# Spatial gating with 32-column stationary tiles and a feature-major result

### Which function is being tuned?

```python
z = rmsnorm(x, g_pre) @ w_in
u, v, ga, xb, gb, q, gc = jnp.split(z, cuts, axis=-1)
vn = rmsnorm(v.reshape(n, t, 4, 96), g_v)              # by head
ws = jnp.where(tril(128, 128), w_s, 0)                 # (head, i, j)
mixed = jnp.einsum('hij,ncjhd->ncihd', ws, chunks(vn)) + b_s.T[:, :, None]
out_a = u * mixed * silu(ga)
# out_b: convolution and RG-LRU scan, * silu(gb); out_c: attention, * silu(gc)
o = jnp.concatenate([out_a, out_b, out_c], axis=-1) @ w_out
y = x + rmsnorm(o, g_post)
```

### What does the change do?

The stationary operand of a spatial product is now 32 features of one head of one chunk of `v_tok`, the moving operand the head's 128x128 weights. Four heads write the four 32-partition strips of a PSUM bank, so the result is feature-major in the order (j, head, r), with 96 features of a head as 3 times 32. The columns of v, ga and u in `w_in` and the first 384 rows of `w_out` are put in this order on the host; ACT's two evictions of the transposed v write it back to (head, j, r). The bias becomes a table `b_rows` with one row for each partition's head, loaded by four more DMAs. The 27 transposes go; the 8 sample rows are brought feature-major by 12 small products with columns of the identity. The multiplication into the gate reads SBUF instead of PSUM.

```diff
-SPATIAL_BANKS = (6, 7, 4, 5, 3, 4, 6, 7)
+SPATIAL_BANKS = (6, 7, 5, 6, 7, 4)
+SAMPLE_BANK = 6
...
+                    sp.wait_ge(conv_stored, 48)
+                    sp.wait_ge(conv_done, 3)
+                    for h in range(AH):
+                        sp.dma_start(b_rows[32 * h:32 * h + 32, :], d["b_rows"][h].partition_broadcast(32)).then_inc(tables_in, 16)
...
-                    if 7 <= n <= 10:
-                        pe.wait_ge(mix_done, n - 4)
+                    if n in (8, 10):
+                        pe.wait_ge(mix_done, 3 if n == 8 else 6)
...
             def spatial(i):
-                c0, h = i // AH * 4, i % AH
-                pe.wait_ge(vn_done, i // AH + 1)
+                half, j = i // 3, i % 3
+                pe.wait_ge(vn_done, half + 1)
...
-                pe.matmul(ps[:, SPATIAL_BANKS[i], 0:AW].rearrange("p (c n) -> p c n", c=4), wsT[:, h, :],
-                          v_tok[:, c0:c0 + 4, h * AD:(h + 1) * AD], start=True, stop=True).then_inc(sp_done, 1)
+                for c in range(4):
+                    for h in range(AH):
+                        at = h * AD + 32 * j
+                        last = pe.matmul(ps[32 * h:32 * h + 32, SPATIAL_BANKS[i], c * P:(c + 1) * P],
+                                         v_tok[:, 4 * half + c, at:at + 32], wsT[:, h, :], start=True, stop=True)
+                last.then_inc(sp_done, 1)
...
             for g in range(NG):
                 gemm(15 + (g + 1) // 3, (g + 1) % 3, 1 - (g + 1) // 3)
-                for c in range(3 * g, 3 * g + 3):
...
-                    for j in range(3):
-                        last = pe.transpose(ps[:, MIX_BANKS[c % 3], j * P:(j + 1) * P],
-                                            v_tok[:, c, j * P:(j + 1) * P], ident[:, :])
-                    last.then_inc(mT_done, 1)
+            pe.wait_ge(mix_done, 7)
+            for j in range(3):
+                for h in range(AH):
+                    at = h * AD + 32 * j
+                    last = pe.matmul(ps[32 * h:32 * h + 32, SAMPLE_BANK, j * NS:(j + 1) * NS],
+                                     v_tok[:, NCH, at:at + 32], ident[:, P - NS:P], start=True, stop=True)
+            last.then_inc(mT_done, 1)
...
-                    act.activation(v_tok[:, c, :], ps[:, 6 + c % 2, 0:AW], ACT.Copy).then_inc(vt_used, 1)
+                    act.activation(head_tiles(v_tok[:, c, :]), tile_heads(ps[:, 6 + c % 2, 0:AW]),
+                                   ACT.Copy).then_inc(vt_used, 1)
...
             def mixed(i):
...
+                dve.tensor_tensor(by_head(v_tok[:, 4 * half:4 * half + 4, :], j),
+                                  ps[:, SPATIAL_BANKS[i], :].rearrange("p (c h r) -> p c h r", c=4, h=AH),
+                                  b_rows.rearrange("p (h r) -> p h r", h=AH).unsqueeze(1).broadcast_to([P, 4, AH, 32]),
+                                  ALU.add).then_inc(mix_done, 1)
...
+            def times_a(i):
+                half, j = i // 3, i % 3
+                out = mixT[:, j, 512 * half:512 * half + 512].rearrange("p (c h r) -> p c h r", c=4, h=AH)
+                dve.wait_ge(mix_done, i + 1)
+                dve.tensor_tensor(out, by_head(v_tok[:, 4 * half:4 * half + 4, :], j), out, ALU.mult).then_inc(a_done, 1)
```

More of the change, by code:

```diff
@@ L62 @@
 for _name, _n in (("g_pre", 8), ("g_mem", 8), ("w_conv", 12), ("b_conv", 3), ("b_a", 3), ("b_x", 3),
-                  ("lam", 3), ("st_conv", 72), ("st_h", 24), ("b_s", 4), ("g_post", 8)):
+                  ("lam", 3), ("st_conv", 72), ("st_h", 24), ("g_post", 8)):
     PAR[_name] = _at
@@ L69 @@
 FIRST_PARTS = (slice(6, 8), slice(3, 5), slice(0, 2), slice(2, 6, 3))
-MIX_BANKS = (6, 7, 4)
-SPATIAL_BANKS = (6, 7, 4, 5, 3, 4, 6, 7)
+SPATIAL_BANKS = (6, 7, 5, 6, 7, 4)
+SAMPLE_BANK = 6
 NPLAIN = 2
@@ L207, in build, with by_head, tile_heads, head_tiles @@
         v_tok = zf[:, TT:TT + 9 * AW].rearrange("p (c n) -> p c n", c=9)
+        b_rows = zf[:, TT + 9 * AW + 12:TT + 9 * AW + 12 + P]
+        def by_head(t, j):
+            return t.rearrange("p c (h j r) -> p c h j r", h=AH, j=3)[:, :, :, j, :]
+        def tile_heads(t):
+            return t.rearrange("p (j h r) -> p j h r", j=3, h=AH)
+        def head_tiles(t):
+            return t.rearrange("p (h j r) -> p j h r", j=3, h=AH)
         v_sq = probsT[:, 0:2 * AW].rearrange("p (c n) -> p c n", c=2)
@@ L518, in _ @@
             sp.wait_ge(scan_done, 4)
-            sp.wait_ge(mT_done, 9)
-            sp.wait_ge(a_done, 9)
+            sp.wait_ge(mT_done, 1)
+            sp.wait_ge(a_done, 7)
             def load_wo(n):
@@ L868, in spatial @@
             def spatial(i):
-                c0, h = i // AH * 4, i % AH
-                pe.wait_ge(vn_done, i // AH + 1)
+                half, j = i // 3, i % 3
+                pe.wait_ge(vn_done, half + 1)
                 if i < 2:
                     pe.wait_ge(vt_used, 9)
-                elif i < 4:
+                elif i == 2:
                     pe.wait_ge(gate_used, 6)
-                elif i < 6:
-                    pe.wait_ge(gate_used, i + 3)
-                else:
-                    pe.wait_ge(mix_done, i - 5)
-                pe.matmul(ps[:, SPATIAL_BANKS[i], 0:AW].rearrange("p (c n) -> p c n", c=4), wsT[:, h, :],
-                          v_tok[:, c0:c0 + 4, h * AD:(h + 1) * AD], start=True, stop=True).then_inc(sp_done, 1)
+                elif i < 5:
+                    pe.wait_ge(mix_done, i - 2)
+                else:
+                    pe.wait_ge(gate_used, 8)
+                for c in range(4):
[4 more added lines that the diff above has]
+                last.then_inc(sp_done, 1)
             pe.wait_ge(const_set, 6)
@@ L886, in _ @@
                 if q % 2 == 0:
-                    for i in range(2 * q, 2 * q + 4):
+                    for i in range(3 * (q // 2), 3 * (q // 2) + 3):
                         spatial(i)
@@ L893, in _ @@
                 gemm(15 + (g + 1) // 3, (g + 1) % 3, 1 - (g + 1) // 3)
-                for c in range(3 * g, 3 * g + 3):
[L895 to L899, removed]
-                    for j in range(3):
-                        last = pe.transpose(ps[:, MIX_BANKS[c % 3], j * P:(j + 1) * P],
-                                            v_tok[:, c, j * P:(j + 1) * P], ident[:, :])
-                    last.then_inc(mT_done, 1)
+            pe.wait_ge(mix_done, 7)
[5 more added lines that the diff above has]
+            last.then_inc(mT_done, 1)
             for g in range(1, NG):
                 gemm(16, g, 0)
-                pe.wait_ge(a_done, 9)
+                pe.wait_ge(a_done, 7)
                 gates(2, g - 1)
@@ L1266, in _ @@
                         act.wait_ge(vsum_done, c - 1)
-                    act.activation(v_sq[:, c % 2, :], ps[:, 6 + c % 2, 0:AW], ACT.Square).then_inc(vsq_done, 1)
+                    act.activation(head_tiles(v_sq[:, c % 2, :]), tile_heads(ps[:, 6 + c % 2, 0:AW]),
+                                   ACT.Square).then_inc(vsq_done, 1)
                     if c in (2, 5):
                         act.wait_ge(ga_done, c // 2)
-                    act.activation(v_tok[:, c, :], ps[:, 6 + c % 2, 0:AW], ACT.Copy).then_inc(vt_used, 1)
+                    act.activation(head_tiles(v_tok[:, c, :]), tile_heads(ps[:, 6 + c % 2, 0:AW]),
+                                   ACT.Copy).then_inc(vt_used, 1)
                 if g == 0:
@@ L1297, in _ @@
             split_tile(17)
-            act.wait_ge(mT_done, 9)
+            act.wait_ge(a_done, 3)
             for g in range(NG):
@@ L1584, in _ @@
             low_w(13, 1)
-            pool.wait_ge(tables_in, 32)
+            pool.wait_ge(tables_in, 96)
             pool.affine_select(out=wsT[:, :, :], in_=wsT[:, :, :], compare_op=ALU.is_ge, fill=0.0, base=0,
@@ L1983, in mixed @@
             def mixed(i):
-                c0, h = i // AH * 4, i % AH
+                half, j = i // 3, i % 3
                 dve.wait_ge(sp_done, i + 1)
-                dve.tensor_tensor(v_tok[:, c0:c0 + 4, h * AD:(h + 1) * AD],
-                                  ps[:, SPATIAL_BANKS[i], 0:AW].rearrange("p (c n) -> p c n", c=4),
-                                  pc("b_s", h, 1).unsqueeze(2).broadcast_to([P, 4, AD]), ALU.add).then_inc(mix_done, 1)
+                dve.tensor_tensor(by_head(v_tok[:, 4 * half:4 * half + 4, :], j),
+                                  ps[:, SPATIAL_BANKS[i], :].rearrange("p (c h r) -> p c h r", c=4, h=AH),
+                                  b_rows.rearrange("p (h r) -> p h r", h=AH).unsqueeze(1).broadcast_to([P, 4, AH, 32]),
+                                  ALU.add).then_inc(mix_done, 1)
             def mixed_samples():
@@ L2005, in _ @@
             evac(13, 1, zT[:, 8, grp(1)])
-            dve.wait_ge(tables_in, 32)
+            dve.wait_ge(tables_in, 96)
             times_factor(0)
@@ L2015, in _ @@
             mixed(2)
-            mixed(3)
             times_factor(1)
@@ L2020, in _, with samples_a @@
             evac(14, 1, zT[:, 9, grp(1)])
+            mixed(3)
```

(43 more changed lines are left out.)

### What did one profiled run look like?

The page is one execution under the profiler, slowest core; times in us unless marked ns, Lnnn a source line. Parts: engine busy times, 40 slices in busy tenths (PEclk is TensorE's granted clock), DMA queues, the critical chain, the costliest instruction groups (busy, mean ns, idle before and its releaser), DMA issues. The chain is left out here.

```text
span 370.1 us, 6203 instructions
## 1 busy us (share of the span) xinstructions
PE 362.2 (98%) x2406; PEld 338.3 (91%) x2406; DVE 288.7 (78%) x398; ACT 222.9 (60%) x407; POOL 146.0 (39%) x110
## 2 busy tenths in 40 slices
PE   8999999999999999999999999999999999999993
PEld 7999889999999999999999899999998889988883
DVE  4997988736658676656657999796499999779986
ACT  6986965876446446448859914954949228370522
POOL 1030074478658428843394064401551763000000
PEclk9999999999999999999999999999999999999999
DMA  7998235511310333325410101703204023030353
GB/s 273 408 401 287 67 107 123 160 68 58 113 58 2 115 121 108 125 78 199 135 57 10 50 0 60 278 8 118 110 2 170 2 83 147 2 117 0 111 204 144
DMA packets 21181, 43.28 MB, mean 117 GB/s; under 512 B 4600, under 2 KB 8992, under 8 KB 20896
## 3 DMA queue, kind: packets, MB, share of 16 engines
q1 hardware_dynamic: 21008, 42.81, 34.0%
q10 hardware_dynamic: 144, 0.08, 0.1%
HBM read 38.01 MB, written 4.87 MB: 116 GB/s over the span
## 5 line engine op out<-in xcount | busy, mean ns | idle before, releaser
L575 PE MATMUL ps<-x_hi,w_hi 128*128 128x344 f32 x258 | 83.4, 323 | 0.0
L575 PE MATMUL ps<-x_hi,w_lo 128*128 128x344 f32 x258 | 82.4, 319 | 0.0
L575 PE MATMUL ps<-x_lo,w_hi 128*128 128x344 f32 x258 | 82.4, 319 | 0.0
L1476 POOL TENSOR_TENSOR w_lo<-w_stage,w_hi 128x1024 fp32r<-128x1024 f32 x9 | 24.8, 2759 | 77.5 <-ACT w_hi L1033 63.6
L575 PEld LDWEIGHTS ps<-x_hi,w_hi 128*128 128x128 f32 x258 | 48.5, 188 | 0.6 <-issue 0.4
L575 PEld LDWEIGHTS ps<-x_lo,w_hi 128*128 128x128 f32 x258 | 48.4, 188 | 0.2
L575 PEld LDWEIGHTS ps<-x_hi,w_lo 128*128 128x128 f32 x258 | 48.5, 188 | 0.0
L698 PE MATMUL ps<-x_hi,w_hi 128*128 128x258 f32 x128 | 36.8, 288 | 0.0
L698 PE MATMUL ps<-x_hi,w_lo 128*128 128x258 f32 x128 | 36.2, 283 | 0.0
L698 PE MATMUL ps<-x_lo,w_hi 128*128 128x258 f32 x128 | 36.2, 283 | 0.0
L698 PEld LDWEIGHTS ps<-x_hi,w_hi 128*128 128x128 f32 x128 | 24.3, 190 | 0.0
(11 more groups left out here) (394 smaller groups left out, 1098.0 us busy)
## 6 DMA issues: line engine op xcount, KB each, us to landing
w_stage<-in_w_tiles SPq DMA_DIRECT2D x9, 512.0 KB, 3.4
mixT<-in_xT SPq DMA_DIRECT2D x8, 516.0 KB, 8.5
w_stage<-in_w_tiles SPq DMA_DIRECT2D x16, 256.0 KB, 3.2
x_ring<-in_x_all SPq DMA_DIRECT2D x6, 512.0 KB, 4.2
o_y<-zT SPq DMA_DIRECT2D x5, 512.0 KB, 2.9
zT<-in_w_mem SPq DMA_DIRECT2D x4, 512.0 KB, 12.1
cache<-in_kc SPq DMA_DIRECT2D x8, 256.0 KB, 3.0
cache<-in_vcT SPq DMA_DIRECT2D x8, 256.0 KB, 3.2
```

Source lines behind the costliest of these rows:

```text
L575: last = pe.matmul(ps[:, bank, 0:GN], w[:, slot, wk], xx[:, k, cols], start=(x == 0 and n == 0), stop=(x == KT - 1 and n == 2))
L1476: pool.tensor_tensor(w_lo[:, slot, :], w_stage[:, slot, :], w_hi[:, slot, :].bitcast(F), ALU.subtract).then_inc(wlo_done, 1)
```

### How fast was the old version?

| | before |
|---|---|
| median of three runs | 372.14 us (371.9 to 373.16) |
| profiled execution, its own time | 371.84 us |
| its span | 370.1 us |
| mean granted TensorE clock | 0.999 |
| PE busy | 362.2 us, 98% |
| DVE busy | 288.7 us, 78% |
| ACT busy | 222.9 us, 60% |
| POOL busy | 146.0 us, 39% |

### What happened to the run time?

New time over old: 0.9941, so faster.

| | before | after |
|---|---|---|
| median time | 372.5 us (371.9 to 373.16, 4 runs) | 370.1 us (369.98 to 371.09, 4 runs) |
| ratio, 95% interval | 1 | 0.9941 [0.9924, 0.9957] |
| profiled execution, its own time | 371.84 us | 371.09 us |
| its span | 370.1 us | 369.3 us |
| mean granted TensorE clock | 0.999 | 0.996 |

The kernel became faster by about 0.6%, or 2.2 us, where 2.7 us more was forecast. The profiled execution of after was the slowest of its four, and that of before, at 371.84 us, was faster than any of its own four, so the two spans differ by less than the medians.

What follows compares the result with a forecast made beforehand. The prediction took TensorE to bound the kernel: 11.4 us added (10.6 and 0.8) less 8.5 us removed gives 2.9 us more, a little off for vanished waits. Likeliest 374.8 us, range 370.3 to 378.6.

Steps and rivals of the forecast that it cites:

- What bounds the kernel: Whole kernel: TensorE bounds it, busy 362.2 us of a 370.1 us span, so its work goes into time almost one for one.
- What is removed: Old spatial products, 5.1 us for both halves, and 27 transposes, three times 1.14 us: together 8.5 us less on TensorE.
- The step that failed: New spatial products: only two records run at once, so 192 records at 0.055 us each add 10.6 us.
- The evidence for that step: Rows of 128x64 tiles before the change: 16 records of 256 columns take 1.95 us, so two run at once.
- the hold-up: New spatial products: a product's two passes follow each other on one tile, and the second delays the next tile's first.
- The 24 small records for the sample rows: Tiny TensorE records added for the sample rows, put at about 0.8 us.
- The waits: New waits on mix_done and a_done are met in time; a little taken off for waits that vanish with the transposes.
- The other side: New spatial products: all four tiles overlap, 192 records take about 6 us, kernel 1.7 us sooner, about 370.4 us; faster 0.20.

### Why was the prediction wrong?

The prediction forecast 374.8 us, slower than before, and the kernel went from 372.5 to 370.1 us. It became faster because the 27 transposes, 3.0 us of TensorE's time, are gone, while the products that make them needless cost only 1.3 us more than the old ones. The main cause of that low price is that all four column tiles of TensorE work at once. The new spatial products come in two halves of 48 products, or 96 records, as each product takes two passes: the records of a half take 2.56 us in steps, 27 ns each, where the prediction had 55 ns each. In the trace they start in fours, 7 ns apart, one four every 109 ns. The proof is in runs that change the order of the same products: with 24 records in a row on one tile the half took 9.18 us and the kernel 384.07 us, with two tiles in turn 4.76 us and 375.28 us, with four in turn 2.56 us and 370.1 us. A full-width record of the same 128 columns takes 112 ns, and a quarter of that is 28.

- **What bounds the kernel** was right. TensorE is 98% busy in both profiles, and the kernel's time followed the length of the spatial products in every run that changed it: with 3.36 us more in each half (8 records in a row on one tile) it rose by 6.6 us, with 6.62 us more in each by 13.5 us.
- **What is removed** was slightly too much: 8.5 us was forecast and 8.1 us measured. The spatial products were right at 2.57 us a half. The transposes were put at 1.14 us a group, which holds the tail of the last one; between two projection products a group takes 0.99 us. With the 27 transposes put back, unread, the kernel took 373.55 us, 2.99 us more than without them.
- **The step that failed** is the price of what is added. The prediction took it that the two passes of a product follow each other on one tile and that the second holds up the first pass of the next tile, so that no more than two run at once. The runs show that it does not hold it up. Work for another tile starts while work is still queued on the busy one: in every order that stays on a tile, the next tile's first record started while three records of the busy tile had still to start, and each change of tile gained 0.38 to 0.41 us. In the new kernel only one waiting pass on each busy tile has to be overtaken. The forecast was 10.6 us for 192 records; they take 5.1 us.
- **The evidence for that step was misread.** The attention rows of the kernel before, 16 records of 256 columns in 1.95 us, were rightly read as two passes at once. But those products use two column tiles, so they could show no more than two; what was a ceiling of those rows was taken for one of the engine. With two tiles in turn, 48 records on a pair, the new products too take 50 ns a record, close to the 55 forecast, and the kernel 375.28 us, close to the 374.8. The single records of those rows also spoke against the hold-up, as shown below.
- **What was left out** is the hand-over of the array between full-width and narrow work, about 0.29 us for each of the three blocks of narrow products, 0.9 us in all. It is most of what makes the spatial products dearer than before: 2.96 against 2.57 us a half. The 24 small records for the sample rows were put at 0.8 us and cost 0.50, of which 0.29 is this hand-over.
- **The waits** were judged rightly: none of the waits of TensorE that the trace lists lies in the changed stages.
- **The other side** was named and priced well: all four tiles overlap, about 6 us for the 192 records, 370.4 us in the end. It was given one chance in five. The sum with what was measured is 2 x 2.96 + 0.50 - 8.11, or 1.7 us less, inside the interval of the measured ratio, which is 1.6 to 2.8 us. That it meets the 1.7 us of this side so exactly is luck: what is added and what is removed were each put about 0.4 us too high.

That there is no hold-up could have been read off the trace of the kernel before. In the attention rows, too, the two passes of a product come one behind the other on one tile and the next product goes to the other tile. If the second pass held up the next tile, the first record would stand alone for about 0.2 us. But the first two start 7 ns apart and the third 0.26 us later (timeline of before, 90.94 to 91.2; one record is 0.43 us long):

```profile
90.95 0.44 PE L678 MATMUL ps<-probsT,kv 128*64 128x256 f32 x2
```

The Trainium skill, page "TensorE: Matmul & The Clock Gate", section "Part 3: Packing small matmuls — row/col tiling", says that matmuls on different tiles run at the same time, with a reorder window for weight loads, and gives 2.38 times for three column tiles. The runs here agree and go further: from full width to four tiles in turn, 10.61 to 2.56 us, is 4.1 times.

### What carries over to other kernels?

Four narrow products are as cheap as one full-width product of the same moving columns (4 x 27 against 112 ns a pass) if successive products go to different column tiles, with about 0.3 us more for each block of them between full-width work. So the order of the loops decides: the same 96 products took 384.07 us or 370.1 us of kernel time. A transpose that a swap of the operands makes needless is a gain of its full time on a bound TensorE, here 0.11 us each. And a row that shows two things at once says nothing of a limit of two when only two were there to run.

### What was not expected of the hardware?

- A record of 8 moving columns on 32-column tiles is very cheap: 24 of them took 0.38 us, of which 0.18 us is the length of one, so that a step is 9 ns, weight load included. They use four tiles in turn and start in fours, one four about every 32 ns.
- Entering and leaving narrow tiles costs about 0.29 us together, once for a whole block of products; the weight loads stand idle for 0.2 us each time. Full-width records of the same data type between the same neighbours showed no such gap.
- The gain at a change of tile is much the same for 32 and 64 columns and for one or two tiles in turn, 0.38 to 0.41 us. Each time the next tile started when three records of the busy tile, or of each of the two, had still to start. What sets this number was not tested.
